# Encoder layer on eight cores: adaLN's weight blocks issued first, and the last stage's first loads moved into attention

## The diff under test

Stage 1: adaLN's four weight blocks each have a buffer (the third and fourth in KT and Vaug, unused at that time) and are issued first; w_in comes in five parts instead of four, behind them; the x tiles of the second block are loaded once the second w_in part is in, and their squares, norm and transposes are moved later in each engine's order. The transposes of the first block stand between adaLN's second and third blocks. Stage 5: the first four pairs of weights and x tiles 2 and 3 are fetched at T = 497, w_down's eleven parts at T = 498 to 508, and the first tile's residual is computed ahead of attention's last copies. The buffers are laid out anew for it: x tiles 2 and 3 go to the second half of x1.

```diff
@@ buffers and the order of issue, stage 1
...
+                wa += [KT[:].rearrange("p (k n) -> p k n", k=8), Vaug[:].rearrange("p c g d -> p (c g d)").rearrange("p (k n) -> p k n", k=8)]
@@ def sp_stage1
                     load_trig(0)
-                    load_trig(1)
...
+                    sp.wait_ge(win_in[1], 16)
                     load_x(1)
+                    load_trig(1)
@@ def pool_stage1
-                    for n in range(2):
+                    for n in range(4):
                         pool.dma_start(out=wa[n], in_=wada_d[n]).then_inc(wa_in[n], 16)
-                    pool.dma_start(out=win[:, :, 0:784], in_=win_d[:, :, 0:784]).then_inc(win_in[0], 16)
+                    for i, (c0, c1) in enumerate(((0, 784), (784, 1296), (2320, 2832), (1296, 1808), (1808, 2320))):
+                        pool.dma_start(out=win[:, :, c0:c1], in_=win_d[:, :, c0:c1]).then_inc(win_in[i], 16)
...
                     x_rstd(0)
-                    for n in range(2, 4):
-                        pool.wait_ge(ada_row, n - 1)
-                        pool.dma_start(out=wa[n % 2], in_=wada_d[n]).then_inc(wa_in[n % 2], 16)
-                    for i, (c0, c1) in enumerate(((784, 1808), (2320, 2832), (1808, 2320))):
-                        pool.dma_start(out=win[:, :, c0:c1], in_=win_d[:, :, c0:c1]).then_inc(win_in[i + 1], 16)
...
-                    x_rstd(1)
...
+                        if p == 0:
+                            x_rstd(1)
@@ def pe_stage1
                     for n in range(4):
-                        pe.wait_ge(wa_in[n % 2], 16 * (n // 2 + 1))
+                        if n == 2:
+                            for u in range(4):
+                                turn_x(0, u)
+                        pe.wait_ge(wa_in[n], 16)
...
                     pe.wait_ge(ada_mod, 4)
-                    for u in range(4):
-                        turn_x(0, u)
...
+                                if p == 1:
+                                    pe.wait_ge(win_in[3], 16)
...
-                            if tb + 1 < NB:
-                                turn_x(tb + 1, ti)
+                            if tb + 1 < NB and (tb or ti):
+                                turn_x(tb + 1, ti if tb else ti - 1)
...
                                 for f in range(8, 12):
                                     feature(tb, f)
+                                if tb == 0:
+                                    turn_x(1, 3)
@@ def act_stage1
-                    for tt in range(8):
+                    for tt in range(4):
                         square(tt)
...
+                            if p == 0:
+                                for i2 in range(4):
+                                    square(4 + i2)
@@ def dve_stage1
-                        if ti == 0 and tb + 1 < NB:
+                        if (ti == 0 and tb or p == 1) and tb + 1 < NB:
                             norm_x(tb + 1)
...
@@ def sp_stage2, at the steps of attention
+                        if T == 497:
+                            sp.wait_ge(wcast, 16 * 44)
+                            wait_M_left(sp)
+                            for n in range(4):
+                                load_w(n)
+                            for tt in range(2, 4):
+                                load_x5(tt)
@@ def pool_stage2
+                        if T == 498:
+                            pool.wait_ge(wcast, 16 * 44)
+                            wait_M_left(pool)
+                        if 498 <= T < 509:
+                            load_wd(T - 498)
@@ def dve_stage2
                     for T in range(NS):
+                        if T == NS - 1:
+                            wait_M_left(dve)
+                            residual1(0)
                         if T % 16 == 15:
                             out_copies(T // 16)
@@ last stage: layout and first loads
-                wdT = sb(p5, "wdT", [128, NJ, 1024], BF16)
+                hid = sb(p5, "hid", [128, NJ, 512], BF16)
...
-                hid = sb(p5, "hid", [128, NJ, 512], BF16)
+                wdT = sb(p5, "wdT", [128, NJ, 1024], BF16)
...
-                xt = [xt5[:, i * 1024:(i + 1) * 1024] for i in range(2)]
+                xt = [xt5[:, i * 1024:(i + 1) * 1024] for i in range(2)] + [x1[:, 1, i, :] for i in range(2, 4)]
...
-                def wait_A_left(eng):
-                    eng.wait_ge(pe_den, NS)
+                def wait_M_left(eng):
                     eng.wait_ge(dve_y4, 16)
                     eng.wait_ge(pool_hq, 48)
...
@@ def sp_stage5
-                    wait_A_left(sp)
-                    for n in range(2):
-                        load_w(n)
-                    for tt in range(2, 4):
-                        load_x5(tt)
-                    for n in range(2, 4):
-                        load_w(n)
                     spread_rec(31)
                     store_y(31)
@@ def pool_stage5
-                    wait_A_left(pool)
-                    for q in range(11):
-                        pool.dma_start(out=wdT[:, q * 2:q * 2 + 2, :], in_=wd_d[:, q * 2:q * 2 + 2, :]).then_inc(wd_in, 16)
-                        if 1 <= q < 5:
-                            rstd5(q - 1)
+                    for tt in range(4):
+                        rstd5(tt)
                     scale_y(31)
@@ def dve_stage5
-                    wait_A_left(dve)
-                    residual1(0)
```

More of the change, by code:

```diff
@@ L110, in build @@
         const_pool = sem("const_pool")
+        mask_in = sem("mask_in")
         const_sp = sem("const_sp")
@@ L183, in build @@
                 wa = [raw[i][:].rearrange("p a b -> p (a b)")[:, 0:4096].rearrange("p (k n) -> p k n", k=8) for i in range(2)]
+                wa += [KT[:].rearrange("p (k n) -> p k n", k=8), Vaug[:].rearrange("p c g d -> p (c g d)").rearrange("p (k n) -> p k n", k=8)]
                 QC, FMC, VMC = 0, 784, 2320
-                wa_in, win_in, x_in = sems("wa_in", 2), sems("win_in", 4), sems("x_in", 4)
+                wa_in, win_in, x_in = sems("wa_in", 4), sems("win_in", 5), sems("x_in", 4)
                 c_in, rope_in, trig_in = sem("c_in"), sem("rope_in"), sems("trig_in", 2)
@@ L293, in pool_stage1 @@
                     x_rstd(0)
-                    for n in range(2, 4):
-                        pool.wait_ge(ada_row, n - 1)
-                        pool.dma_start(out=wa[n % 2], in_=wada_d[n]).then_inc(wa_in[n % 2], 16)
-                    for i, (c0, c1) in enumerate(((784, 1808), (2320, 2832), (1808, 2320))):
-                        pool.dma_start(out=win[:, :, c0:c1], in_=win_d[:, :, c0:c1]).then_inc(win_in[i + 1], 16)
-                    pool.dma_start(out=masku[:], in_=triu_d).then_inc(const_pool, 16)
-                    pool.dma_start(out=maskl[:], in_=tril_d).then_inc(const_pool, 16)
-                    x_rstd(1)
+                    pool.dma_start(out=masku[:], in_=triu_d).then_inc(mask_in, 16)
+                    pool.dma_start(out=maskl[:], in_=tril_d).then_inc(mask_in, 16)
                     pool.wait_ge(rope_in, 80)
@@ L343, in pe_stage1 @@
                     for n in range(4):
-                        pe.wait_ge(wa_in[n % 2], 16 * (n // 2 + 1))
+                        if n == 2:
+                            for u in range(4):
+                                turn_x(0, u)
+                        pe.wait_ge(wa_in[n], 16)
                         if n:
                             pe.wait_ge(ada_mod, n)
-                        pe_ada_row(n, wa[n % 2], ps[4])
+                        pe_ada_row(n, wa[n], ps[4])
                         pe_ada_col(n, ps[5])
                     pe.wait_ge(ada_mod, 4)
-                    for u in range(4):
-                        turn_x(0, u)
                     def turn_qk(p):
@@ L423, in pe_stage1 @@
                                 if tb == 0:
-                                    pe.wait_ge(win_in[3], 16)
+                                    pe.wait_ge(win_in[4], 16)
                                 for f in range(8, 12):
                                     feature(tb, f)
+                                if tb == 0:
+                                    turn_x(1, 3)
                     for f in range(4):
@@ L489, in act_stage1 @@
                                     conv(8 * (tb - 1) + f)
+                            if p == 0:
+                                for i2 in range(4):
+                                    square(4 + i2)
                             if tb + 2 < NB:
-                                for i2 in ((), (0,), (1, 2), (3,))[ti]:
+                                for i2 in (((), (0,), (1, 2), (3,)) if tb else ((), (), (0, 1), (2, 3)))[ti]:
                                     square(4 * (tb + 2) + i2)
@@ L595, in dve_stage1 @@
                             values(p)
-                        if tb + 1 < NB:
-                            turned_x(tb + 1, ti)
+                        if tb + 1 < NB and (tb or ti):
+                            turned_x(tb + 1, ti if tb else ti - 1)
+                        if p == 3:
```

(49 more changed lines are left out.)

## The computation

```python
mod = silu(c) @ w_ada + b_ada
sh1, sc1, g1, sh2, sc2, g2 = split(mod, 6)
h = rms_norm(x, norm_mix_g) * (1 + sc1) + sh1
q_a, k_a, v_a, qk_m, v_m, o_m, gates = split(h @ w_in)       # 2832 columns
y_attn = axial_gqa_attention(q_a, k_a, v_a)                  # 8 heads, 2 KV heads, width 64
y_mem = bidirectional_mlstm(silu(conv5(qk_m)), v_m, o_m, gates)  # 4 heads, width 128
x = x + g1 * (concat(y_attn, y_mem) @ w_out)
h = rms_norm(x, norm_ffn_g) * (1 + sc2) + sh2
x = x + g2 * ((silu(h @ w_gate) * (h @ w_up)) @ w_down)      # hidden width 2816
out = rms_norm(x, final_norm_g)
```

## Where the time went without the edit

| what | value |
| --- | --- |
| time, median of 3 runs | 2602.78 us (2601.46 to 2605.53) |
| the profiled execution: its time, and its span on the slowest core | 2602.5 us, 2600.9 us |
| spans of the 8 cores | 2583.3 to 2600.9 us |
| TensorE (PE) busy | 2426.1 us, 93% |
| ScalarE (ACT) busy | 1368.9 us, 53% |
| 0 to 130 us: moved by DMA | 18.83 MB, mean 145 GB/s; DMA engines 9 tenths busy until about 95 us |
| 0 to 130 us: w_in part of columns 784 to 1808, issue to landing | 32.6 us |
| 1440 to 1560 us: w_down parts (11 of 512 KB) and x tiles (2 of 512 KB), issue to landing | 9.7 and 12.1 us median |

### Its profile

How to read it: one execution, slowest core, us unless ns; L and a number is a source line. 1 busy time by engine, 2 the same in 40 slices (tenths; PEclk the granted TensorE clock), 3 DMA queues, 4 the chain that set the end, 5 groups by cost and what they waited for, 6 DMA issues and landing times.

```text
span 2600.9 us, 45351 instructions; the slowest of 8 cores (2583.3 to 2600.9 us)
## 1 busy us (share of the span) xinstructions
PE 2426.1 (93%) x14870; PEld 1018.1 (39%) x14870; DVE 1061.5 (41%) x1957; ACT 1368.9 (53%) x1739; POOL 483.1 (19%) x754
## 2 busy tenths in 40 slices
PE   3899999899999999999999968999999999999996
PEld 1344444322333333333333323444444444444443
DVE  1665665211254555555554321424242424242422
ACT  1345544799988989989999931112121212121210
POOL 1232332111233333333322210001010101010100
PEclk7999999999999999999999989999999999999998
DMA  9543331413554544454331065252525252526251
GB/s 183 107 102 81 95 94 41 114 38 59 83 100 85 88 73 93 66 72 112 75 65 47 26 129 172 89 164 95 170 91 170 92 172 88 174 87 174 87 149 41
DMA packets 153475, 262.87 MB, mean 101 GB/s; under 512 B 32480, under 2 KB 66528, under 8 KB 152032
## 3 DMA queue, kind: packets, MB, share of 16 engines
q1 hardware_dynamic: 135296, 205.30, 29.3%
q0 software_dynamic: 17952, 54.67, 11.9%
HBM read 251.21 MB, written 58.11 MB: 119 GB/s over the span
## 4 chain that ended last, share of the span: by engine, by line
PE 72%; ACT 13%; issue 5%; DMA 4%; DVE 4%; SPq 1%; POOL 0%; ACTq 0%; DVEq 0%; POOLq 0%
PE psall L1379 12%; PE psall L1403 11%; PE psall L1409 11%; ACT s_PT L1060 11%; PE psall L906 7%; PE psall L924 6%; PE psall L367 5%; PE psall L1358 4%; PE psall L936 3%; PE psall L385 2%; PE psall L374 2%; PE psall L398 2%; DMA s_win<-w_in 2%; DMA s_convb<-convbT 1%; PE psall L403 1%
## 5 line engine op out<-in xcount | busy, mean ns | idle before, releaser
L1060 ACT ACTIVATE s_PT<-psall 128x1024 bf16<-128x1024 f32 x1024 | 956.4, 1055 | 58.1 <-PE psall L906 50.8
L906 PE MATMUL psall<-s_q_t,s_KT 64*128 64x512 bf16 x2048 | 403.4, 387 | 30.2 <-ACT s_PT L1060 20.8
L1455 ACT ACTIVATE s_sg<-psall 128x512 f32<-128x512 f32 x176 | 104.9, 596 | 478.5 <-PE psall L1403 478.5
L1403 PE MATMUL psall<-s_KT,s_wgt 128*128 128x512 bf16 x1408 | 336.0, 382 | 10.4 <-DMA s_wgt<-wg_s 7.8
L1409 PE MATMUL psall<-s_KT,s_wut 128*128 128x512 bf16 x1408 | 333.2, 379 | 0.0
L924 PE MATMUL psall<-s_PT,s_Vaug 128*64 128x512 bf16 x2048 | 322.0, 395 | 0.1
L1524 DVE TENSOR_TENSOR s_hid<-s_sg,psall 128x512 bf16<-128x512 f32 x176 | 120.9, 687 | 465.1 <-PE psall L1409 458.7
L1379 PE MATMUL psall<-s_wdT,s_hid 128*128 128x512 bf16 x1408 | 309.8, 379 | 0.9 <-DVE s_hid L1524 0.9
L906 PEld LDWEIGHTS psall<-s_q_t,s_KT 64*128 64x128 bf16 x2048 | 111.2, 93 | 329.7 <-issue 294.5
L1403 PEld LDWEIGHTS psall<-s_KT,s_wgt 128*128 128x128 bf16 x1408 | 138.2, 98 | 178.7 <-issue 14.5
L936 PE MATMUL psall<-s_PT,s_ones_b 128*32 128x512 bf16 x2048 | 205.6, 392 | 0.0
(11 more groups left out here) (172 smaller groups left out, 2554.1 us busy)
## 6 DMA issues: line engine op xcount, KB each, us to landing
s_wgt<-wg_s SPq DMA_DIRECT2D x176, 256.0 KB, 2.7
s_wut<-wu_s SPq DMA_DIRECT2D x176, 256.0 KB, 2.7
s_xt<-x SPq DMA_DIRECT2D x64, 512.0 KB, 7.7
s_xt<-w_ada POOLq DMA_DIRECT2D x32, 256.0 KB, 6.0
s_rb<-rec_s SPq DMA_DIRECT2D x64, 128.0 KB
s_QK<-qk_s SPq DMA_DIRECT2D x32, 256.0 KB, 8.1
s_mb<-mix_s SPq DMA_DIRECT2D x8, 1024.0 KB, 6.6
out<-s_Osb POOLq DMA_DIRECT2D x16, 512.0 KB, 3.0
```

The costliest lines, as they stand in the source:

```text
L906: mm = pe.matmul(ps[2 * sl + e][:, :], KT[hp:hp + 64, kt * 128:(kt + 1) * 128], q_t[qb % 2][hp:hp + 64, pr, :], start=True, stop=True)
L1060: act.activation(out=PT[g % 6][:], in_=psall[:, sl * 1024:(sl + 1) * 1024], func=AF.Exp, scale=0.125).then_inc(act_exp, 1)
L1403: mm = pe.matmul(bg[:, :], wgt[n % 4][:, k * 128:(k + 1) * 128], h2T[:, k, :], start=(k == 0), stop=(k == 7))
L1455: act.activation(out=sg[n % 2][:], in_=ps[2 * (j % 2)][:, :], func=AF.Silu).then_inc(act_sg, 1)
```

## Measured

About level: a run takes 0.42% less time than it did.

The changed kernel took 2593.7 us, the median of 6 runs; the kernel before took 2604.69 us, the median of 6. The ratio is 0.9958, with a 95% interval of 0.9944 to 0.9973: about 11 us faster, where 34 were forecast. In this and in all later comparisons, runs in which the cores of one die were granted a lower clock than the others are left out of the ratios; they still stand in the medians, so the ratio is the number to read.

What follows compares the result with a forecast made beforehand. TensorE, busy for 93% of the span, sets the end, so only its standing time can be won: 13 us at the start, 14 and 9 at the junction, 36 less about 2; 2569 us, 2558 to 2583 8 times in 10.

Steps and rivals of the forecast that it cites:

- the fifth weight pair: Junction, after gate/up begins: the 7.8 us stall for this pair and its half-speed matmuls go, about 9 us.
- gate/up begins near 1533, 14 us earlier: Junction: with tile 2's x present, gate/up follows the output projections sooner, near 1533 instead of 1546.8 us: 14 us.
- the second block's start near 110 us: a gain of 13 us: Start: reordered loads let the projection begin near 50 us and the second token block near 110 instead of 123.4.
- The step behind it: Start, after the projection begins near 50: w_in parts and second block's x land by 80 to 85, block near 110 us.
- The forecast's strongest way to the other side: Late second-block x costs the start 20 us, w_down's traffic eats the junction's gain: about 2610 us; slower 0.02.

## Looking back

### Why the prediction was right about the weights and wrong about the two starts

**The main cause of the outcome.** The kernel became about 11 us faster (ratio 0.9958, 0.9944 to 0.9973), and it was one wait: the fifth pair of gate and up weights, which cost 7.8 us and half-speed matmuls behind it (3.57 us instead of 1.89), is in time. On the mean of the 8 cores the gate, up and down products of the last stage's first block became 9.6 us shorter, of 9.9 us in the mean span. With the whole start undone and only the end of attention changed, the kernel still measured 0.9969 (0.9955 to 0.9982).

**Right: the fifth weight pair, forecast at 9 us, measured 9.6.** Its load is issued behind the reciprocals' round trip for attention's last group. In the kernel before that round trip met w_down's traffic: the 4 KB store of the reciprocals took 9.4 us to land. Now w_down is in by then, the store takes 1.4 us, and the pair is issued at 1554.84 us instead of 1566.08, on the slowest core of each. It stays in time even where the gate products begin 8 us earlier (78.1 us from there to block 1, with GpSimd's statistics put first). This term was right in mechanism and size.

**Wrong: "gate/up begins near 1533, 14 us earlier".** On the mean core it begins 34.8 us after attention's last matmul, against 34.0 before. The failed step is that x would be present when the output projections end and that residual, square, norm and transposes would then follow at once. GpSimd computes the norm's statistics, in program order behind its scaling of attention's last output group but one (group 30 of 0 to 31), and that scaling waits for a round trip of small transfers through SyncE's queue: denominators out and in, reciprocals out and in. The prefetch made this round trip late in two ways: w_down's 5.6 MB on GpSimd's queue filled the DMA engines from 1482 us on, and the 4 KB store of the reciprocals was queued behind 3 MB of weights and x on SyncE's own queue. On the mean core it took 46.7 us instead of 10.9. And x tile 2, issued at 1498.9 us, itself landed only at 1527. The chain of waits of the changed kernel shows it (start us, us, what):

```profile
1486.84 5.92 DMA den_s<-s_dsb
...
1498.90 6.56 SPq L1300
...
1505.50 3.60 SPq L1300
...
1509.21 19.37 DMA rec_s<-s_den
...
1532.42 0.06 POOL s_yst L852
```

The store of the denominators took 5.9 us and their load up to 12.6 (1.9 before), so VectorE had the reciprocals only at 1506.7. SyncE was held until 1509.1 by the issues of the two x tiles, and the store then took 19.4 us to land. So a round trip that the prediction's sum left out was made late by the prefetch, and passed the delay on through an in-order engine. Two remedies were tried, each by itself. With GpSimd's statistics put ahead of the scaling, all DMAs as they were, the stretch shrank from 34.8 to 26.4 us and the ratio to before was 0.9930 (0.9903 to 0.9957, from two runs). With the 3 MB issued behind the store, the store took 6.9 us and the stretch 28.2 us, while the round trip still took 36.3 us: the larger part of its delay came with w_down's early loads.

Of the 14 us forecast, the better of the two recovers 7.6 (34.0 less 26.4); both together were not tried. What is then missing is mostly x itself: with the statistics first, tile 2's residual waited 4.3 us for it on the slowest core (3.9 on the mean core) and ran 15.6 us after attention's last matmul, where the forecast implies 11.2 (1533 less 11.5 less 1510.3); from there to the gate products it took 12.4 us, as against the 11.5 forecast. The output projections also took 12.2 us instead of 10.5 in the changed kernel (the residual put ahead of the copies may be the cause; it was not tried by itself), but with x as late as it is they don't set this time.

The Trainium skill, page "DMA: Bandwidth & Descriptors", section "Queues, rings and completion order", says that on each DMA engine descriptors are consumed in ring order, and that the engine takes turns between the rings that have work. The traces agree for the 4 KB store: 19.4 us behind 3 MB on the same queue, 6.9 us ahead of it with w_down still running on the other queue, 1.4 us with both idle (over the 8 cores: 17.6 to 21.3, 6.9 to 9.1, and 1.4).

**Wrong: "the second block's start near 110 us: a gain of 13 us".** On the mean core it moved from 124.2 to 123.1 us. The failed step was to let the projection begin near 50 us, 10 us behind adaLN's last weights; it began at 69.5. The weights did land at 38.9 us (issued at 3.9, 35.0 us to landing), as forecast. But VectorE may not touch adaLN's first row before five constants of together 56 KB have landed, and they are queued behind the x tiles; with four adaLN blocks and all of w_in issued at once on GpSimd's queue, instead of two blocks and one part, they came at 43.6 us instead of 33.0. Behind that stand 28.4 us of serial work (column products, evictions, matmuls at a granted clock that was 0.60 of full speed in the mean of 35 to 70 us on that core, norm, transposes): all four blocks, since none could start before the constants, where the forecast took 10 us for what follows the last weights. With the constants ahead of x nothing was gained (0.9962, projection at 70.4 us), since the last x tile then came 20 us later and the norm waited for it in the middle of the chain. With the constants first and the norm and transposes moved behind adaLN's third and fourth block, the chain wasn't interrupted: the projection began at 57.5 us instead of 69.5 and the ratio was 0.9951 (0.9935 to 0.9966).

The step behind it held. From the projection's start to the second block the forecast had 60 us (50 to 110), and w_in's parts in by 80 to 85 us. With that uninterrupted chain this stretch took 60.6 us (57.5 to 118.1), with 7.2 us of new waits for w_in in it. In the changed kernel it took only 53.6 us, with the last part of w_in landing at 87, since a projection that begins late finds its weights there: its timeline has no wait for w_in left. So 6.1 us of the 13 are there with it (124.2 to 118.1), and the 7 that are missing match the 7.5 us by which the projection still began later than 50; what held it that long was not followed further.

The same page of the Trainium skill, section "Issuing engines are not separate DMA queues", says that transfers started by different engines run on the same 16 DMA engines and interleave. The traces agree: convb, 4 KB on SyncE's queue, took 26.3 us beside two adaLN blocks and a part of w_in on GpSimd's queue and 36.0 us beside four blocks and all of w_in; and the denominators' 4 KB load took up to 12.6 us beside w_down on GpSimd's queue and 1.9 us without it.

**The forecast's strongest way to the other side** had two halves. The second, traffic of w_down delaying attention's last round trips and eating the junction's gain, named the right place. It was weighed as a rare loss, while it came up in every run with the change as it stands and ate the gain of one of three terms whole. What stays open is how the delay at the junction splits once w_down alone is moved, and what the residual's new place costs; no run isolated either. Attention itself was 4 us shorter on the mean core (1377.8 against 1381.9 us) in the kernel with the uninterrupted chain, whose attention is the same. That goes with the chip: the kernel before, measured beside it, had a mean span over its cores of 2589.6 us, against 2593.7 on the chip of the other experiments. Beside that kernel the one with the uninterrupted chain was 13.8 us shorter on the mean core, the changed kernel 9 to 10 us; the difference of 4 to 5 us fits the 5.1 us by which its second block began earlier.

### What to carry to other kernels

Before loads are moved forward, list every small transfer that will be in flight with them, on whatever queue, and follow each one to the engine that waits for it and to what stands behind that wait in that engine's program. Bulk ahead of it in its own queue costs it most, but bulk on another queue costs it too: here 4 KB took 1.4 us alone, 6.9 us beside w_down and 19.4 us behind 3 MB as well. Where such a wait can't be shortened, take the work that doesn't need it out from behind it: that alone gave back 8.4 us. When the weights of a short stage come early, price the stage's serial chain as the trace shows it, from the last input of any kind, constants too. And read the marks on all cores: here two of three expected terms came to -1.1 and +0.9 us, which no single core's span would have shown.

### What the runs showed of the hardware

- Five small constants, 56 KB together, put ahead of four x tiles of 512 KB on the same queue, delayed the arrival of the tiles from 7.1 to 25.9 us to 36.5 to 45.9 us, with GpSimd's weights loading beside them. They are cheap in bytes only: the last of them, 4 KB, took 25.6 us to land even with nothing large ahead of it in its queue.
- Issuing became slow behind a backlog on the engine's own queue, not merely with busy DMA engines: behind eight weight loads (2 MB) SyncE took 6.56 and 3.60 us to issue two x tiles, and then 3.62 us for the 4 KB store of the reciprocals. The same store with no bulk ahead of it on the queue was issued in 0.35 us, though the DMA engines were as full (their busy share was above 0.99 in both stretches).
- A 4 KB load on SyncE's queue took up to 12.6 us to land while another queue's 512 KB loads kept the DMA engines full and SyncE's own queue held next to nothing (0.02 MB of 3.31 MB in 20 us); it took 1.9 us without them.
- GpSimd issued all eleven parts of w_down within 5.9 us from 1481.7 us on, once its wait for an earlier store had ended, though the program lists them one to a step of attention, and a step takes about 1.8 us. A place in an unrolled program is a time only for an engine that waits there.
